# A two-layer encoder trunk: 32 of layer 2's 44 gate and up weight tiles copied once to bf16 in DRAM

### Which function is being tuned?

```python
D_MODEL, BATCH, SEQ, DEPTH = 1024, 8, 2048, 2
FFN_HIDDEN = 2816

def swiglu(h, w_gate, w_up, w_down):
    return (jax.nn.silu(h @ w_gate) * (h @ w_up)) @ w_down

for layer in range(DEPTH):
    hn = rmsnorm(h, norm_mix_g[layer])
    ...   # xbc = silu(causal_depthwise_conv(...)) in layer 0
    h = h + mix
    hn = rmsnorm(h, norm_ffn_g[layer])
    h = h + swiglu(hn, ffn_gate_w[layer], ffn_up_w[layer], ffn_down_w[layer])
return rmsnorm(h, final_norm_g)
```

### What does the change do?

Two weights of the sequence "gate, up" alternate in `p_gu`, 44 tiles a layer. A DRAM tensor `b_gu` holds 32 of layer 2's in bf16. During the convolution stage GpSimd issues eight DMAs, after units 2, 8, 14, ... 44, each of which casts four tiles from DRAM to DRAM. In layer 2 the first 32 gate and up tiles of every block are loaded from `b_gu`. GpSimd waits for the copies before the first weight load of that part. Tiles 32 to 43, the output and down tiles and layer 1 stay as they are.

```diff
@@ build
     constants(C)
+    C.w1_gu = C.dram("b_gu", [32, 128, 1024], BF16)
+    C.w1_copied = C.event("w1_copied", sw=True)
     layer0_mixer(C)
     layer1_mixer(C)
@@ xbc_stream, pool
                 g.wait_ge(*halo.at(it))
                 g.tensor_copy(hal[:, it % 4, :], xr[it % 3][:, 512:515]).then_inc(*halo_kept.inc())
+                if it % 6 == 2:
+                    u = it // 6 * 4
+                    g.dma_start(out=C.w1_gu[u:u + 4], in_=I["p_gu"][1][u:u + 4]).then_inc(*C.w1_copied.inc())
                 if it == 15:
@@ f_stream, load
         kind, b, i = unit_at[n]
-        src, k = {"out": (Wo, nh), "gu": (Wg, 8), "dn": (Wd, 11)}[kind]
+        src, k = {"out": (Wo, nh), "gu": (C.w1_gu if layer and i < 32 else Wg, 8), "dn": (Wd, 11)}[kind]
@@ mixer1_ffn1
     def ring_free():
         nc.gpsimd.wait_ge(*C.vg_mm.at(127))
+        nc.gpsimd.wait_ge(*C.w1_copied.now())
```

### What did one profiled run look like?

One profiled execution on the slowest core, in us unless ns is written; L12 is line 12 of the kernel. 1 busy time (PEld: TensorE's weight loads), 2 busy tenths in 40 slices (PEclk: granted clock), 3 DMA queues, 4 the chain that ended last, 5 costly groups with the idle time before them and its releaser, 6 DMA issues.

```text
span 2367.8 us, 35252 instructions; the slowest of 8 cores (2329.5 to 2367.8 us)
## 1 busy us (share of the span) xinstructions
PE 1989.8 (84%) x11239; PEld 938.9 (40%) x11432; DVE 1160.1 (49%) x1751; ACT 821.0 (35%) x1233; POOL 672.2 (28%) x955
## 2 busy tenths in 40 slices
PE   2558678648999999999869999798997997999997
PEld 0334444213444444444324444344443453444333
DVE  6648787675635647422155333243453453353332
ACT  2216566423633624411041344243331231231411
POOL 0001010245444534423103300122452453353221
PEclk9669999757999999999979999899998999999999
DMA  5411222328999899899652642556897898898796
GB/s 141 82 27 37 50 57 64 96 77 177 152 173 149 150 169 163 134 140 152 113 114 70 145 118 76 134 140 147 149 176 143 156 171 163 149 175 139 116 212 144
DMA packets 239954, 304.12 MB, mean 128 GB/s; under 512 B 79952, under 2 KB 143504, under 8 KB 238112
## 3 DMA queue, kind: packets, MB, share of 16 engines
q0 software_dynamic: 97136, 188.33, 50.6%
q1 hardware_dynamic: 142640, 113.53, 16.2%
HBM read 438.02 MB, written 52.04 MB: 207 GB/s over the span
## 4 chain that ended last, share of the span: by engine, by line
PE 61%; DVE 6%; DMA 5%; issue 4%; ACT 3%; SPq 2%; POOL 1%; DVEq 0%; ACTq 0%; POOLq 0%; PEldq 0%
PE f_ps L1405 12%; PE l_ps L1405 10%; PE l_ps L1907 8%; PE l_ps L1360 6%; PE f_ps L1360 6%; PE l_ps L1382 5%; PE f_ps L1382 4%; DMA a_V<-d_V 2%; PE l_x L2048 2%; PE l_x L2087 1%; PE l_x L2093 1%; DMA l_region<-p_gu 1%; SPq L2385 1%; PE l_x L2074 1%; DVE x_yb L1719 1%
## 5 line engine op out<-in xcount | busy, mean ns | idle before, releaser
L1405 PE MATMUL l_ps<-l_region 128*128 128x512 bf16 x1374 | 325.9, 387 | 15.3 <-DVE l_region L1484 7.7
L1405 PE MATMUL f_ps<-f_hn,f_w 128*128 128x512 bf16 x1374 | 316.6, 382 | 11.0 <-DVE f_aT L1461 5.1
L1907 PE MATMUL l_ps<-l_region 128*128 128x512 bf16 x995 | 236.9, 387 | 8.9 <-SPq L162 4.1
L1405 PEld LDWEIGHTS l_ps<-l_region 128*128 128x128 bf16 x1408 | 136.7, 99 | 179.6 <-issue 38.4
L1405 PEld LDWEIGHTS f_ps<-f_hn,f_w 128*128 128x128 bf16 x1408 | 134.8, 98 | 176.9 <-issue 23.3
L1360 PE MATMUL l_ps<-l_region 128*128 128x512 bf16 x686 | 155.4, 379 | 1.4 <-DMA l_region<-p_dn 0.4
L1332 POOL DMA_DIRECT2D l_region<-p_gu x176 | 95.1, 541 | 215.1 <-PE l_ps L1405 156.2
L1360 PE MATMUL f_ps<-f_aT,f_w 128*128 128x512 bf16 x689 | 154.3, 379 | 1.0 <-issue 0.3
L1332 POOL DMA_DIRECT2D f_w<-p_gu x176 | 94.9, 541 | 195.2 <-PE f_ps L1405 153.4
L1907 PEld LDWEIGHTS l_ps<-l_region 128*128 128x128 bf16 x1024 | 99.9, 100 | 121.0 <-issue 18.5
L1918 ACT ACTIVATE l_region<-l_ps 128x512 bf16<-128x512 f32 x128 | 76.0, 597 | 199.5 <-PE l_ps L1907 192.7
(11 more groups left out here) (374 smaller groups left out, 3321.2 us busy)
## 6 DMA issues: line engine op xcount, KB each, us to landing
f_w<-p_gu POOLq DMA_DIRECT2D x176, 256.0 KB, 5.8
l_region<-p_gu POOLq DMA_DIRECT2D x176, 256.0 KB, 8.2
f_w<-p_dn POOLq DMA_DIRECT2D x64, 352.0 KB, 9.0
l_region<-p_dn POOLq DMA_DIRECT2D x64, 352.0 KB, 8.2
l_region<-p_out POOLq DMA_DIRECT2D x64, 256.0 KB, 5.2
f_w<-p_out POOLq DMA_DIRECT2D x64, 192.0 KB, 4.9
l_region<-p_vg POOLq DMA_DIRECT2D x9, 1024.0 KB, 10.0
hT<-p_xT SPq DMA_DIRECT2D x4, 2048.0 KB, 17.3
```

Source lines behind the costliest of these rows:

```text
L1405: ins = t_.matmul(ps[i % 3][:], w[:, k, :], hn[:, k, :], start=(k == 0), stop=(k == KT - 1))
L1907: ins = nc.tensor.matmul(C.P3[n % 3][:], hnT[:, k, t * 128:(t + 1) * 128], w_ring[i % 3][:, k, :], start=(k == 0), stop=(k == KT - 1))
```

### How fast was the old version?

| | |
|---|---|
| time, median of 3 | 2376.49 us (2366.35 to 2579.85) |
| profiled execution: time, span | 2369.27 us, 2367.8 us |
| spans of the 8 cores | 2329.5 to 2367.8 us |
| granted clock of the 8 cores | 0.922 to 0.93 |
| PE busy | 1989.8 us (84%) |
| DVE busy | 1160.1 us (49%) |
| ACT busy | 821.0 us (35%) |
| POOL busy | 672.2 us (28%) |
| HBM read, written | 438.02 MB, 52.04 MB |

### Faster or slower?

Run time went down by 0.65%.

| | before | after |
|---|---|---|
| time, median of 9 | 2366.35 us (2358.91 to 2579.85) | 2350.19 us (2347.05 to 2423.01) |
| ratio | | 0.9935, 95% interval 0.9913 to 0.9957 |
| profiled execution: time, span | 2369.27 us, 2367.8 us (core 0) | 2350.74 us, 2349.2 us (core 7) |
| spans of the 8 cores | 2329.5 to 2367.8 us | 2323.5 to 2349.2 us |
| HBM read, written | 438.02, 52.04 MB | 421.24, 60.42 MB |

The kernel is 0.65% faster, about 15 us of 2366; within 2%. The highest times of both are runs in which a die ran at a lower clock; the ratio leaves them out.

The account below looks back on a forecast made before the run. TensorE was taken to set the pace in layer 2's feed-forward part. 2376 - 13 (a_V 8, gate tiles 3, output tiles 2) + 3 for the copies = 2366, taken as 2365 us, range 2342 to 2386.

Parts of the forecast that it names:

- the first median of before: Whole kernel: the sum started from 2376 us; the profiled execution stood 7 us under the median.
- TensorE sets the pace and little of the freed DMA time counts: Layer 2's feed-forward part: TensorE busy 130 of 150 us; about 102 us of DMA time freed, little on its path.
- the copies find room, at most 3 us: Convolution stage: copies add 50 us of DMA time at a share of 0.18 to 0.26; at most 3 us reach the path.
- the price of a packet: Software queue's weight loads: 197 ns a packet, also applied to the copy's 4096 rows.
- the 0.9 assumed from the ring load: Convolution stage: eight copy issues of about 0.9 us each cost GpSimd 7 us.
- The gate tile term: Layer 2's feed-forward part: TensorE waited 3.3 us for gate weights, of which 3 us were counted as gained.
- The a_V term: Attention beside layer 2's feed-forward part: TensorE waited 25.0 us for two a_V loads; a third, 8 us, counted as gained.
- The reason given for counting only a third: Layer 2: the first wait falls where output tiles load, which the change leaves as they are; no separate size.
- The output tile term: Layer 2's feed-forward part: TensorE waited 6.8 us for output weights, of which 2 us were counted as gained.

### Why was the prediction nearly right, and where its terms were off?

The prediction was 2365 us within 2342 to 2386, 11 us under the first median of before, with a chance of 0.91 for within 2%. Measured: 2350.19 us, ratio 0.9935, about 15 us less than the 2366.35 us that the median of before is over 9 runs. Range and direction hold; two terms of the sum were too small and one was nothing. Of the 15 us by which 2365 lay too high, 10 come from the starting point, as the first median of before was high, and 5 from the terms.

**The main cause.** Loading 32 of 44 gate and up tiles as bf16 frees DMA time in layer 2 (DMA share from 0.90 to 0.75 between 1650 and 1800 us). TensorE gets it back at two places. The loads of a_V, an input of the attention that SyncE's queue loads while GpSimd's loads the weights, arrive in time where they had been late: on the slowest core TensorE's wait for them fell from 25.0 to 10.2 us. And in the last of the four blocks the gate tiles arrive in time, which is worth about 8 us on every core. With the gate and up tiles cut to an eighth, both waits were zero on all eight cores and the kernel took 0.9847 of the time before.

**That TensorE sets the pace and little of the freed DMA time counts: right.** Predicted were 102 us of sixteen-engine time freed; it was about 98 us by the slowest cores and 129 us by the averages over eight cores. The share came down to 0.72 to 0.79 on the slowest core (some 0.75 predicted). 15 us of it reached the end.

**That the copies find room, at most 3 us: right.** Predicted were 50 us of DMA time, as 4096 packets; it was 60 us by the windows of the convolution stage and 72 us by the averages over eight cores, in only 384 packets, so the price of a packet that the sum used doesn't hold for them. With the copies alone the kernel took 1.0008 of the time before (0.9986 to 1.0029), and the convolution stage was between nothing and some 3 us longer. VectorE's wait for the halo went from 20.3 to 21.0 us in this row of the page after (line, engine, operation | busy, mean ns | idle before, releaser):

```profile
L725 DVE SCALAR_TENSOR_TENSOR acc<-xr,cw,acc 128x512 f32<-128x512 f32 x144 | 107.0, 751 | 46.8 <-POOL xr L740 21.0
```

An issue took GpSimd 0.5 us, not the 0.9 assumed from the ring load, by the row of the copies (min/median/max in ns):

```profile
L749 POOL DMA_DIRECT2D b_gu<-p_gu x8: 491/500/541, 185.4 to 433.6; - x8
```

**The gate tile term, 3 us: mis-sized, 8 us.** It was read off the wait row alone. What the last block gains is more. TensorE's rows of that block on core 7, the same core in both, before and after (xcount | busy, mean ns | idle before):

```profile
L1405 PE MATMUL l_ps<-l_region 128*128 128x512 bf16 x352 | 82.5, 387 | 9.4 <-DVE l_region L1484 3.8 <-DMA l_region<-p_gu 3.2 <-issue 1.0
L1360 PE MATMUL l_ps<-l_region 128*128 128x512 bf16 x176 | 39.3, 379 | 0.6 <-DMA l_region<-p_dn 0.6
```

```profile
L1410 PE MATMUL l_ps<-l_region 128*128 128x512 bf16 x352 | 79.5, 385 | 4.4 <-DVE l_region L1489 3.8
L1365 PE MATMUL l_ps<-l_region 128*128 128x512 bf16 x176 | 39.3, 379 | 0.4 <-DMA l_region<-p_dn 0.4
```

With as many matmuls, idle time fell by 5.0 us (3.2 of it under the DMA's name, 1.0 "issue", 0.8 down a chain over ScalarE) and busy time by 3.0 us. A part of the busy time is the same cost: a matmul shows 379 ns, but in a run without stops eight take 1.89 us, one every 216 ns, so each stop shows some 160 ns more as busy (an estimate from these durations; it gives 2 us for the 13 stops that went, six for a tile, six "issue" and one for ScalarE, so about 1 us is left unexplained). With the bf16 tiles in the fourth block only, the kernel took 0.9972 of the time before (0.9950 to 0.9994), 6.7 us, and the end took 139.7 to 143.6 us against 147.5 to 150.2 before.

**The a_V term, a third of 25.0 us, 8 us: mis-sized, 14.8 us on the slowest cores of the two traces.** That these waits come from the weight loads was right. The Trainium skill, in "DMA: Bandwidth & Descriptors", section "Issuing engines are not separate DMA queues", says that DMAs from any engine run on the same 16 DMA engines and interleave. This kernel's run with the tiles cut to an eighth agrees: SyncE's loads were untouched and TensorE's 25.0 us of waits for them became none. The run doesn't tell the engines from the memory, from which it also read less. With the bf16 tiles in the first three blocks only, the kernel took 0.9941 of the time before (0.9914 to 0.9967), and the worst core waited 10.4 us for a_V; with float32 tiles in these blocks the worst core waited 25.0, 24.5 and 28.4 us in three kernels. In the two kernels compared above these waits cost the slowest core 14.8 us less, and the stretch that holds them was 12.8 us shorter.

**The reason given for counting only a third: wrong.** It was that part of these waits, the first, falls where output tiles are loading. Before, both of the slowest core's waits hung on a_V loads issued beside the last gate tiles of a block, at 1764.3 and 1948.9 us, each behind a load of a_Ks that SyncE took 11.6 and 11.7 us to issue. The one that stayed stands where tiles 32 to 43 of block one and the first down tiles are loading: after, its a_V load was issued at 1765.7 us on the slowest core, one microsecond before the first down tile's. With tiles 12 to 43 in bf16 instead of 0 to 31, no core waited for a_V in the profiled execution, which took 2338.71 us. Its ratio, 0.9926 (0.9885 to 0.9967), is too wide to call it faster than the change, though four of the six executions behind it took 2337.4 to 2340.8 us and none of the change's eight less than 2347 us. That the last gate tiles made the wait, and not the down tiles, rests on this one trace and on the run with an eighth, which left the down tiles alone as well.

**The output tile term, 2 us: nothing.** The wait is 5 to 10 us in every kernel, 6.4 us on the slowest core even with gate tiles cut to an eighth. It comes at 1640 to 1650 us, when the ring is filled for the first time and only output tiles are loading.

**What nobody counted: the metric is the worst of eight.** In the part beside the attention six cores took 544 to 551 us and two 565 and 572 before; after, six took 544 to 545 and two 559 and 560. Which core is late changes from run to run, and there the median core gained 4 us and the slowest 12.

### What carries over to other kernels?

Read every core's waits, not only those of the slowest: a wait on some of the cores still sets the time, and which one has it changes from run to run. When a transfer is to be made cheaper, find what is loading in the microseconds in which another queue's load comes late, and make that cheaper; here the same bytes saved on other tiles of the block removed, in the one execution profiled, a wait that the change had left, and the long issues moved to places where nothing waited for them. A wait row names only part of what a late buffer costs: the stretch from one fixed instruction to the next shows all of it.

### What did the runs show of the hardware?

- An issue on SyncE's queue isn't a fixed cost when the DMA engines are loaded. The third of four loads issued in a row, a_Ks, took from 0.57 to 14.28 us to issue on the slowest core after, by its row (min/median/max in ns), and the load of a_V stood behind it:

```profile
L2390 SPq DMA_DIRECT2D a_Ks<-d_Kst x16: 573/2818/14278, 1495.3 to 2075.0; - x16
```

Its median was 3.46 us on the slowest core before. With the gate and up tiles cut to an eighth it was 0.94 us, and the two long issues left, 14.7 and 11.1 us, stood beside down and output tiles, which were loaded whole:

```profile
L2386 SPq DMA_DIRECT2D a_Ks<-d_Kst x16: 567/940/14730, 1504.6 to 2068.8; - x16
```

- A bf16 tile took half the packets of the cast one. The queue had 97136 packets before and 89328 after, copies included. The page's classes by size show 384 new packets (128 of under 512 B and 256 of 8 KB or more), so the 128 loads that changed had 64 packets less each, 64 instead of 128. The median from issue to landing of such a load was 4.0 us, against 8.2 us for a float32 tile in the same layer and kernel:

```profile
l_region<-b_gu POOLq DMA_DIRECT2D x128, 256.0 KB, 4.0
...
l_region<-p_gu POOLq DMA_DIRECT2D x48, 256.0 KB, 8.2
```

The Trainium skill's fit in "DMA: Bandwidth & Descriptors", section "Anatomy of one DMA — SWDGE (gpsimd) path", 2.0 us plus the bytes at 436 GB/s, gives an estimate of 2.6 us for such a bf16 tile. The trace has 2.7 us as the shortest of the 128 and 4.0 us as the median, under a load of the engines of 0.7 to 0.8.
